# Key halves packed and turned ahead in MLA, router logits moved into the norms, mLSTM heads taken in turn

## The edit

In the mLSTM the selecting matrix `sel` and the limits span all 128 partitions (the unused rows of the limits are set to zero), and the heads' scores, sums, divisions and squares are put in turn. In MLA the weights of queries and of the shared rotary key are copied by VectorE into tiles of 128 columns, with the two rotary halves swapped in columns 96 to 127; the sign is in the sine table, the turning products go, and two heads' keys share a PSUM tile. In the norms ahead of the routers the logits are made with channels' groups side by side in one PSUM bank, 4 groups of 32 rows or 2 of 64, and `route` adds the groups with one product for each half of the tokens.

```diff
@@ -57,6 +57,9 @@
     c["causal_add"] = np.where(p[:, None] >= p[None, :], 0.0, NEG)
     c["key_le"] = (p[:, None] <= p[None, :]) * 1.0
     c["key_lt"] = (p[:, None] < p[None, :]) * 1.0
+    for groups in (2, 4):
+        w = P // groups
+        c[f"group_sum{groups}"] = (p[:, None] % w == np.arange(w)[None, :]) * 1.0
     c["iota"] = np.broadcast_to(np.arange(S)[None, :], (P, S))
...
@@ -88,11 +86,11 @@
     c["inv_b"] = np.ascontiguousarray(np.broadcast_to(f[:, None], (P, 2)))
     inv = (np.float32(10000.0) ** (-np.arange(16, dtype=np.float32) / np.float32(16))).astype(np.float32)
     f = np.zeros(P, np.float32)
-    f[64:80] = inv
-    f[80:96] = inv
+    for b in range(64, P, 16):
+        f[b:b + 16] = inv
     ang = (np.arange(S, dtype=np.float32)[None, :] * f[:, None]).astype(np.float32)
     c["cos_m"] = np.cos(ang)
-    c["sin_m"] = np.sin(ang)
+    c["sin_m"] = np.where(p[:, None] // 16 == 6, -1.0, 1.0) * np.sin(ang)
     names, at, parts = {}, 0, []
...
@@ -328,8 +326,11 @@
                 if late.get(i) is not None:
                     gone(pe, late[i]) if late[i] >= 0 else pe.wait_ge(aside, -late[i])
                 for k, (lhsT, rhs) in enumerate(pairs):
-                    last = nc.tensor.matmul(C.PS[0:M, i % nb, 0:N], lhsT, rhs,
-                                            start=(k == 0), stop=(k == len(pairs) - 1))
+                    sides = lhsT if isinstance(lhsT, list) else [lhsT]
+                    m = M // len(sides)
+                    for x, w in enumerate(sides):
+                        last = nc.tensor.matmul(C.PS[m * x:m * x + m, i % nb, 0:N], w, rhs,
+                                                start=(k == 0), stop=(k == len(pairs) - 1))
                 last.then_inc(summed, 1)
             if tensor_end:
...
@@ -483,7 +477,10 @@
                 dst, _, bias = affine
                 for k in range(per):
                     act.wait_ge(scaled, k + 1)
-                    nc.scalar.activation(dst[:, k, :], dst[:, k, :], ACT.Identity, bias=bias[:, k:k + 1])
+                    nc.scalar.activation(dst[:, k, :], dst[:, k, :], ACT.Identity, bias=bias[:, k:k + 1]).then_inc(normed, 1)
+            if router is not None:
+                act.wait_ge(logits, 1)
+                nc.scalar.copy(router.sums(C), C.PS[:, LOGIT_BANK, 0:S])
         @block.tensor
         def _(pe):
@@ -505,9 +502,42 @@
                         last = nc.tensor.matmul(sums[:, g, :], mat, sq[:, tile, :],
                                                 start=(j == 0), stop=(j == per - 1))
                 last.then_inc(square_sum, 1)
-def modulated_norm(C, tag, gain, shift, scale, loads=(), before=None, ahead=()):
+            if router is not None:
+                if loads:
+                    pe.wait_ge(landed, 16 * len(loads))
+                w = P // router.groups
+                for k in range(KT):
+                    g = k % router.groups
+                    pe.wait_ge(normed, k + 1)
+                    last = nc.tensor.matmul(C.PS[w * g:w * g + w, LOGIT_BANK, 0:S], router.weights(C, k, w), affine[0][:, k, :],
+                                            start=(k == g), stop=(k + router.groups >= KT))
+                last.then_inc(logits, 1)
+LOGIT_BANK = 6
+class Router:
+    def __init__(self, outputs, groups):
+        self.outputs, self.groups = outputs, groups
+    def weights(self, C, k, w):
+        return C.B[8][:, k * self.outputs:k * self.outputs + w]
+    def bias(self, C):
+        return C.B[8][:, 352:352 + self.outputs]
+    def sums(self, C):
+        return C.B[8][:, 1200:1200 + S]
+    def group_sum(self, C):
+        return C.B[8][:, KT * self.outputs:KT * self.outputs + P // self.groups]
+def modulated_norm(C, tag, gain, shift, scale, loads=(), before=None, ahead=(), router=None):
     nc = C.nc
...
@@ -819,9 +849,7 @@
     t, misc = C.t, C.B[4]
     gates = t["a_w_in"].rearrange("(k p) n -> p k n", p=P)[:, :, 3072:3080]
     return [(misc[:, 32 * g:32 * g + 32].rearrange("p (k n) -> p k n", n=4), gates[:, :, 4 * g:4 * g + 4]) for g in range(2)] + [
-            (misc[0:4, 64:64 + 512].rearrange("p (h m) -> p h m", h=4),
-             C.const("sel")[0:4, :].rearrange("p (h m) -> p h m", h=4)),
-            (misc[:, 576:704], C.const("key_le"))]
+            (misc[:, 64:64 + 512], C.const("sel")), (misc[:, 576:704], C.const("key_le"))]
 ML_UNITS = "wawaawaawaawaawaaa"
...
@@ -890,6 +918,7 @@
         @block.vector
         def _(dve):
             link = linker(dve, chain)
+            nc.vector.memset(B5[:, 5 * S:7 * S], 0.0)
             link(nc.vector.memset(ones4, 1.0))
             link(nc.vector.tensor_scalar(gf, gf, C.v("b_if", 1)[0:4, :], None, ALU.add))
...
@@ -939,13 +968,13 @@
     SQ = tiles3(C.B[8])
     dn = [C.B[9][:, 512 + h * S:512 + (h + 1) * S] for h in range(4)]
     R4 = tiles3(C.B[5], 0, 4)
-    limits = B5[0:4, 5 * S:7 * S]
+    limits = B5[:, 5 * S:7 * S]
...
@@ -967,14 +996,19 @@
                 for j in range(2):
                     last = nc.tensor.matmul(C.PS[:, h, 0:S], C.ones[:, :], SQ[:, 2 * h + j, :], start=(j == 0), stop=(j == 1))
                 last.then_inc(square_sum, 1)
+            scores(0)
+            scores(1)
             for h in range(4):
                 sums(h)
-            for h in range(4):
-                squares(h)
+                if h < 2:
+                    scores(h + 2)
+                if h:
+                    squares(h - 1)
+            squares(3)
         @block.scalar
         def _(act):
-            for h in range(4):
+            def weights(h):
                 act.wait_ge(bcast, h + 1)
                 nc.scalar.activation(Dm[h][:, 0:S], C.PS[:, h, 0:S], ACT.Relu, bias=ucol[:, h:h + 1], scale=-1.0)
...
@@ -989,10 +1023,16 @@
             def square(h):
                 act.wait_ge(divided, h + 1)
                 nc.scalar.activation(SQ[:, 2 * h:2 * h + 2, :], NUM[:, 2 * h:2 * h + 2, :], ACT.Square).then_inc(squared, 1)
-            for h in range(4):
+            weights(0)
+            weights(1)
+            absolute(0)
+            weights(2)
+            for h in range(1, 4):
                 absolute(h)
-            for h in range(4):
-                square(h)
+                if h == 1:
+                    weights(3)
+                square(h - 1)
+            square(3)
             warm(C, ACT.Ln)
...
@@ -1012,19 +1052,26 @@
         @block.vector
         def _(dve):
             link = linker(dve, chain)
-            for h in range(4):
+            def weigh(h):
                 dve.wait_ge(expd, h + 1)
                 diagonal = Dm[h].rearrange("p (b t) -> p b t", t=P)[:, 0:3:2, :]
                 link(nc.vector.tensor_tensor(diagonal, diagonal, key_le.unsqueeze(1).to_broadcast([P, 2, P]), ALU.mult))
                 dve.wait_ge(scored, h + 1)
                 nc.vector.tensor_tensor(Wm[h], C.PS[:, 4 + h, 0:W3], Dm[h], ALU.mult).then_inc(weighted, 1)
-            for h in range(4):
+            def divide(h):
                 dve.wait_ge(abs_den, h + 1)
                 link(nc.vector.tensor_tensor(dn[h], dn[h], C.PS[:, h, S:2 * S], ALU.max))
                 link(nc.vector.reciprocal(dn[h], dn[h]))
                 dve.wait_ge(summed, 2 * h + 2)
                 nc.vector.tensor_tensor(NUM[:, 2 * h:2 * h + 2, :], C.PS[:, 4 + h, :].rearrange("p (v t) -> p v t", t=S),
                                         dn[h].unsqueeze(1).to_broadcast([P, 2, S]), ALU.mult).then_inc(divided, 1)
+            weigh(0)
+            weigh(1)
+            for h in range(4):
+                divide(h)
+                if h < 2:
+                    weigh(h + 2)
             for j in range(KT):
...
@@ -1239,73 +1286,81 @@
     R = tiles3(C.B[5], 5, 2)
     O = tiles3(C.B[6])
     m = C.B[9]
-    rot, mask = m[:, 0:P], m[:, P:2 * P]
+    mask = m[:, P:2 * P]
     cos, sin = m[:, 256:512], m[:, 512:768]
-    tiles = cm_tiles(C, 0, C.X) + cm_tiles(C, 1, C.X, m=96)
+    WQ = C.big[:, 6 * BUF:8 * BUF].rearrange("p (k h c) -> p k h c", k=2, c=P)
+    WK = C.B[8][:, 0:1024].rearrange("p (k c) -> p k c", c=P)
+    T = C.B[8][:, 1024:2048].rearrange("p (n h t) -> p n h t", n=2, h=2)
+    SQ = C.H[:, :, :].rearrange("p j t -> p (j t)")[:, 0:1024]
+    u0 = C.used
+    tiles = cm_tiles(C, 0, C.X) + [(None, [(WK[:, k, :], C.X[:, k, :]) for k in range(KT)], P, S)]
+    def with_turned(dve, aside, w, src, u):
+        C.loaded(dve, u)
+        nc.vector.tensor_copy(w[:, :, 96:112], src[:, :, 80:96]).then_inc(aside, 1)
+        nc.vector.tensor_copy(w[:, :, 112:128], src[:, :, 64:80]).then_inc(aside, 1)
+        nc.vector.tensor_copy(w[:, :, 0:96], src).then_inc(aside, 1)
+    def weights(dve, link, evicted, aside, reply, landed):
+        with_turned(dve, aside, WK, C.unit(u0 + 1), u0 + 1)
+        dve.wait_ge(aside, 3)
+        dve.sem_inc(C.freed(u0 + 1), 1)
+        with_turned(dve, aside, WQ.rearrange("p k h c -> p (k h) c"),
+                    C.unit(u0 + 2).rearrange("p k (h c) -> p (k h) c", c=96), u0 + 2)
```

(135 more changed lines are left out.)

## The program it belongs to

```python
# mLSTM, one head, per token t and key s (A_CHUNK = 128)
log_d = b[..., :, None] - b[..., None, :] + ic[..., None, :]
m_t = jnp.maximum(jnp.max(log_d, axis=-1), log_inter)
d = jnp.exp(log_d - m_t[..., None])
s = jnp.einsum('bhtd,bhsd->bhts', qc, kc) * d
h = num / jnp.maximum(jnp.abs(den), jnp.exp(-m_t))[..., None]
...
# MLA: 16 heads, 64 channels without and 32 with rotation, values of 64
q = (rms_norm(cq, q_norm) @ wq_b).reshape(B, S, MLA_HEADS, MLA_QK)
kv = (rms_norm(ckv, kv_norm) @ wkv_b).reshape(B, S, MLA_HEADS, MLA_NOPE + MLA_V)
q_nope, q_pe = q[..., :MLA_NOPE], rope(q[..., MLA_NOPE:])
k_pe = rope(k_pe[:, :, None, :])
...
def rope(x):
    x1, x2 = xf[..., :half], xf[..., half:]
    return jnp.concatenate([x1 * cos - x2 * sin, x1 * sin + x2 * cos], -1)
...
# routers: 16 outputs in the first block, 4 + 32 in the second
scores = jax.nn.sigmoid((xt @ w_router) ...)
g_logits = (xf @ w_group).astype(jnp.float32) + b_group
e_logits = ((xf @ w_expert).astype(jnp.float32) + b_expert)
```

## Where the time went without the edit

| | before |
|---|---|
| median of 3 runs | 2756.5 us (2754.05 to 2758.31) |
| profiled execution: time, span | 2762.28 us, 2760.5 us |
| mean granted TensorE clock | 0.874 |
| TensorE products (PE) | 2227.6 us busy, 81% |
| weight loads of TensorE (PEld) | 1472.4 us, 53% |
| VectorE (DVE) | 774.0 us, 28% |
| ScalarE (ACT) | 527.5 us, 19% |
| mean DMA rate | 277 GB/s |

### Its profile

One profiled execution on the slowest core, in us unless ns is written; L12 is line 12 of the kernel. 1 busy time (PEld: TensorE's weight loads), 2 busy tenths in 40 slices (PEclk: granted clock), 3 DMA queues, 4 the chain that ended last, 5 costly groups with the idle time before them and its releaser, 6 DMA issues. The chain is left out here.

```text
span 2760.5 us, 37213 instructions
## 1 busy us (share of the span) xinstructions
PE 2227.6 (81%) x14765; PEld 1472.4 (53%) x14765; DVE 774.0 (28%) x1915; ACT 527.5 (19%) x1211; POOL 14.4 (1%) x14
## 2 busy tenths in 40 slices
PE   4967997798799688879979776776899979867665
PEld 3645544556545456867855443435467765444443
DVE  3642121537313114531133111112331142212112
ACT  1122111334211012311121111112341221111102
POOL 0000000000000000000000000000000000000000
PEclk8978997898799788989989988888959989988887
DMA  9934999751799973003149999997303229999994
GB/s 327 369 152 172 390 427 408 255 209 39 311 384 427 400 257 122 1 29 141 62 171 408 427 429 429 428 428 272 122 16 122 92 104 406 427 428 429 428 428 200
DMA packets 128366, 764.35 MB, mean 277 GB/s; under 512 B 16740, under 2 KB 21220, under 8 KB 90344
## 3 DMA queue, kind: packets, MB, share of 16 engines
q1 hardware_dynamic: 128232, 762.49, 68.2%
HBM read 761.41 MB, written 1.05 MB: 276 GB/s over the span
## 5 line engine op out<-in xcount | busy, mean ns | idle before, releaser
L1740 PE MATMUL PS<-ring,scratch 128*32 128x256 f32 x4352 | 343.6, 487 | 206.2 <-DMA ring<-in_moe_w_up 90.6
L1740 PEld LDWEIGHTS PS<-ring,scratch 128*32 128x32 f32 x4352 | 182.6, 139 | 378.9 <-issue 285.9
L331 PE MATMUL PS<-scratch,ring 128*128 128x256 f32 (+2 forms) x1152 | 265.0, 392 | 33.7 <-PEq L140 33.7
L1711 PE MATMUL PS<-ring,scratch 128*64 128x512 f32 x1152 | 268.8, 598 | 21.2 <-DMA ring<-in_moe_w_up 7.9
L331 PEld LDWEIGHTS PS<-scratch,ring 128*128 128x128 f32 (+2 forms) x1152 | 219.5, 192 | 79.1 <-issue 36.9
L2098 DVE TENSOR_TENSOR act_rows<-scratch,PS 128x256 f32<-128x256 f32 x34 | 20.4, 601 | 694.6 <-PE PS L1740 694.6
L1711 PEld LDWEIGHTS PS<-ring,scratch 128*64 128x64 f32 x1152 | 89.3, 137 | 190.4 <-issue 183.7
L1720 PE MATMUL PS<-scratch 128*128 128x64 f32 x1088 | 146.2, 301 | 23.0 <-DVE scratch L1677 23.0
L1720 PEld LDWEIGHTS PS<-scratch 128*128 128x128 f32 x1088 | 144.3, 217 | 24.6 <-DVE scratch L1677 24.6
L331 PE MATMUL PS<-X,ring 128*128 128x256 f32 (+1 forms) x624 | 139.4, 386 | 12.8 <-PEq L140 6.9
L1753 PE MATMUL PS<-ring,scratch 128*32 128x512 f32 x1088 | 133.2, 633 | 14.6 <-DMA ring<-in_moe_w_down 9.7
(11 more groups left out here) (447 smaller groups left out, 2464.7 us busy)
## 6 DMA issues: line engine op xcount, KB each, us to landing
ring<-in_moe_w_down SPq DMA_DIRECT2D x88, 2048.0 KB, 19.1
ring<-in_moe_w_gate SPq DMA_DIRECT2D x64, 2048.0 KB, 18.9
ring<-in_moe_w_gu SPq DMA_DIRECT2D x62, 2048.0 KB, 18.1
ring<-in_moe_w_up SPq DMA_DIRECT2D x62, 2048.0 KB, 19.4
ring<-in_w_ada SPq DMA_DIRECT2D x24, 2048.0 KB, 13.3
scratch<-in_moe_w_down SPq DMA_DIRECT2D x9, 2048.0 KB, 11.6
ring<-in_xa_wkv SPq DMA_DIRECT2D x8, 2048.0 KB, 8.2
ring<-in_a_w_in SPq DMA_DIRECT2D x6, 2048.0 KB, 11.9
```

The source lines that it names most:

```text
L331: last = nc.tensor.matmul(C.PS[0:M, i % nb, 0:N], lhsT, rhs, start=(k == 0), stop=(k == len(pairs) - 1))
L1711: last = nc.tensor.matmul(C.PS[64 * i:64 * i + 64, bank, :], x[:, k, 64 * i:64 * i + 64], w[:, j, col], start=(k == 0), stop=(k == n - 1))
L1740: last = nc.tensor.matmul(C.PS[32 * g:32 * g + 32, bank, 0:S], M.xg[:, k, 32 * i:32 * i + 32], w[:, j, at + S * h:at + S * h + S], start=( ...
```

## Expected

In all three places the order of TensorE, ScalarE and VectorE, not waiting for weights, was taken to set the time. Routers 19, MLA 15 and mLSTM 6 sum to 40 us gained, giving 2716 us, range 2704 to 2732.

## Measured

The edit saved 1.4% of the run time.

| | before | after |
|---|---|---|
| median | 2756.09 us (2754.05 to 2758.31, 4 runs) | 2718.98 us (2715.13 to 2720.02, 4 runs) |
| ratio to before | | 0.9863, 95% interval 0.9846 to 0.988 |
| span of the profiled execution | 2760.5 us | 2718.1 us |
| mean granted TensorE clock | 0.874 | 0.873 |
| PE, PEld busy | 2227.6, 1472.4 us | 2194.2, 1447.0 us |

What follows compares the result with a forecast made beforehand.

Steps and rivals of the forecast that it cites:

- 15 us were forecast: MLA's second projection: turning products go and keys pack in pairs, key part 7 us where 22.8 us passed; gain 15 us.
- The step that two heads' keys of 64 columns run side by side: MLA keys: halves of TensorE's columns seem to run side by side, 8 tiles of 4 x 0.22, 7 us.
- hidden, as forecast: MLA: building the padded weights hides under the input projection.
- 19 us forecast: Four routes: each gains 7.0 - 0.9 - 0.4 - 0.8 = 4.9 us, about 19 us in all.
- 32 products at the head of a route stage stood alone: Route stage: 32 weight-load-and-multiply instructions take 7.01 us after the norm, and nothing overlaps them.
- The estimate for that tail: Left behind the norm's own router products: a last product of 0.8 us and a copy of about 0.37 us.
- 6 us forecast: mLSTM: with heads in turn the dividing chain begins some 8 us earlier, taking in two score steps of about 1.1 us.
- a little more: mLSTM: gain somewhat above 6 us if full-height broadcasts lift the clock sooner; no size given, thought likely.
- The guess that full-height broadcasts would lift the clock sooner: mLSTM: a broadcast pair takes 2.07 us at low clock with 4 of 128 rows; full height likely raises the clock sooner.
- the first sentence of the prediction: All three places: nothing waits for weights, so TensorE, ScalarE and VectorE order sets the time; savings should reach the end.
- The strongest way to the other side: Late router weights, halves in sequence and longer expert waits eat the 40 us: about 2762 us; chance of slower 0.01.

## Afterwards

### Why the prediction was right, and where it was not

The prediction was 2716 us (2704 to 2732), a gain of 40 us from three independent parts; measured were 2718.98 us, a gain of 37 to 38. Two of the three parts came out near their figures by their own mechanism; in the third two errors nearly cancelled inside its stage, and a cost outside it had been left out.

**Main cause.** In three gaps between stretches that are bound by weights, a row of work that ended last was shortened, and nothing gave the time back. With MLA put back alone the kernel was 16 us slower than the change (ratio to before 0.9922 against 0.9863), with the routers put back alone 16.5 us slower (0.9923), with the mLSTM put back alone 3.3 us slower (0.9875): 36 us of 38 in sum, though each difference is good only to 7 or 8 us. The stages show the same with less noise: the second MLA projection fell from 49.10 to 32.55 us, and to 49.07 again with the MLA part put back; the four norms and route stages are 18.0 us longer with the routers put back; the mLSTM's mixing stage fell from 36.95 to 30.54 us.

**MLA: 15 us were forecast, the stage gained 16.5.** The step that two heads' keys of 64 columns run side by side was inferred from an expert product of 64 columns at 0.23 us against 0.44 for one of 128 columns. It held: 64 products of 64 columns took 7.13 us packed, and 14.03 us with each head in a tile of its own, which alone made the stage 6.9 us longer. The Trainium skill, TensorEngine Tiling (Array Packing), Key Properties, says that tiles of the array can load weights and multiply in parallel; this trace agrees, 7.13 against 14.03 us. Its section PSUM Bottleneck warns that after a fourfold speedup the copies out of PSUM may set the pace; here, with two halves, they come near it, 16 copies in 6.79 us beside 7.13 us of products. The other 9.65 us were the turning products' own time on TensorE: between the last query and the last key TensorE had been busy without a gap (23.70 of 23.70 us), 9.5 us of it with them. The stage took 31.10 us instead of 32.55 in two kernels that are the same there, at another clock, so the 16.5 us are good to about 1.5. VectorE's 3.6 us of copies for the padded weights lie in the first MLA projection, which took 20.24 us against 20.44 before: they were hidden, as forecast.

**Routers: 19 us forecast, 18.0 shown.** The step was right that 32 products at the head of a route stage stood alone and that the norm could carry them beside ScalarE's shifts. Before, the 32 of the third route stage took 7.01 us; after, 4 products took 0.61 to 1.01 us, and each norm grew by about 1.6 us for the last product and the copy (1.53, 1.58 and 1.67 us in the first, third and fourth; the second, 14.51 us, is 1.55 us longer than the 12.96 us that it took with the old routers at the same clock). The estimate for that tail was 1.2 us. Side by side wasn't most of it: with all products in one group of columns, the norms were longer by 5.2 us in all, so some 13 of the 18 us come from moving the products under the shifts.

**mLSTM: 6 us forecast; the stage gained 6.4, by another split than forecast, and 2.9 of that was lost ahead of it.** The dividing chain, which ran from 16.4 to 27.9 us into the stage, now runs from 6.9 to 21.5: it starts 9.4 us earlier and is 3.0 us longer for the two heads' weighing that it takes in. The prediction gave the new order of the heads 6 us by itself (a start 8 us earlier, less two score steps) and full height "a little more". The guess that full-height broadcasts would lift the clock sooner held, but the sizes did not: with 4-row broadcasts and the new order, the stage took 34.39 us, 2.6 less than before the change, and with full height 30.54 (30.33 to 31.66 in five kernels), so the order brought 2.6 us and the height about 3.85, 2.7 at the least. With 4 rows the clock rose only 9.6 us into the stage, and the chain began 9.2 us into it. That the stage's sum came out at 6.4 us is in part luck. A second step failed, the first sentence of the prediction, that in all three places nothing waits for weights. The selecting matrix is loaded in the opening, where the DMA engines are busy for 0.97 of the time, and its load grew from 8 to 256 KB. The change and the four altered kernels that kept the large load take 149.7 to 151.6 us for the two stages ahead of the gates; those with 8 KB (the kernel before, the one with the mLSTM put back, the one with 4-row broadcasts) take 148.4 to 148.8. The means differ by 2.4 us, more than the 0.7 us that 248 KB take at 352 GB/s. How it becomes so much wasn't settled. The traces show that four of the five with the large load also have a lower DMA share between 50 and 100 us, after the load, 0.86 to 0.87; the fifth, which lost only 1.1 us, has 0.90, and those with the small load 0.89.

**What of the trace was not the change's.** The profiled spans differ by 42.4 us and the medians by 37.1. The four expert stages, in whose instructions the change has no part, took 6.9 us less in the trace after than in the one before. With the routers put back they took 1444 us, and in the other altered kernels 1443 to 1451. The first two, 498 to 508 us in sum, follow no part of the change. The last two do follow one: 946.5 to 947.1 us in the three kernels without grouped router products (the kernel before, the one with the routers put back, the one with one group of columns) against 942.6 to 943.3 us in the five with them. With one trace of each and no experiment on it, the cause of these 3 to 4 us is open, and so the routers' part may be worth more than its 18 us. One norm ran its sums of squares in 3.72 us before and 5.41 us after. The last norm took 16.49 us before and 19.37 after, where its first 16 products took 3.72 us at full clock and 6.57 us, but 16.51 in the kernel with the mLSTM put back: these two come and go with where a stage falls on the clock's changes.

The strongest way to the other side, which was late router weights, key halves that run one after the other and longer waits of the expert stages, did not happen in any of its three conditions: the norms with loads grew by 1.6 us as those without did, the key halves ran side by side, and the expert stages did not grow in sum.

### What to carry to other kernels

When a profile shows plateaus bound by DMA with gaps between them, shorten the row of work in the gap that ends last, and price each part in its own stage: here the mixing stage took 30.33 to 31.66 us in five kernels that are the same there, where a difference of ratios was good only to 7 or 8 us. Compare stages at the same clock: without a change of its own the second MLA projection took 31.10 or 32.55 us, and the last norm 16.5 or 19.4 us. Small products that stand alone at a stage's head can often ride in the stage before, under another engine's work, and products of 64 or 32 columns can be packed side by side. A constant made larger for TensorE's sake may be paid where it is loaded (here 2.4 us went with 248 KB), so look at the DMA share there before calling it free.

### What the runs showed of the hardware beyond what was expected

TensorE's granted clock did not follow its busy time alone. In the mLSTM's mixing stage before the change it stood at 0.50, the 1.2 GHz level, for 17.65 us in which TensorE was busy for 17.39 us, 8.25 us of that with products of 4 rows out of 128. With 4-row broadcasts and the new order the rise to full clock came 9.6 us into the stage, and with 128 rows 3.75 us (3.4 to 6.1 us in the five kernels with full height). The Trainium skill, TensorE: Matmul & The Clock Gate, What's actually happening, says that the clock is set by how busy TensorE has been recently. The busy share in the profile doesn't order these traces: TensorE was over 90% busy at the low clock with either height, and with full height the stage was 3.85 us shorter (2.7 us against the slowest of the five). This rests on one kernel with 4 rows against five with 128; why the height matters, no run shows.

Whether a row of products lifts the clock also differed between kernels that are the same there. In the first norm the router products in four groups ran at the low clock to their end after the change (0.50 from 229 to 239 us), and with the mLSTM part put back the same products found the full clock 2.8 us after they began.
